# Hybrid HGRN2 and window-attention trunk: narrower stationary tiles for the near scores, fewer waits in the first passes, and an earlier copy of head 0's keys

**Trace summary.** The page is one execution under the profiler, slowest core; times in us unless marked ns, Lnnn a source line. Parts: engine busy times, 40 slices in busy tenths (PEclk is TensorE's granted clock), DMA queues, the critical chain, the costliest instruction groups (busy, mean ns, idle before and its releaser), DMA issues.

```text
span 362.5 us, 6427 instructions; the slowest of 8 cores (361.9 to 362.5 us)
## 1 busy us (share of the span) xinstructions
PE 351.2 (97%) x2054; PEld 290.3 (80%) x2054; DVE 253.6 (70%) x484; ACT 203.2 (56%) x322; POOL 9.3 (3%) x17
## 2 busy tenths in 40 slices
PE   8999999899999999999999999999999989999993
PEld 8777788788898888888888988898787865587672
DVE  2588699878695795577658557877459646887553
ACT  3677567638526725462654348364365348766742
POOL 2100130000000000000000000000000010000000
PEclk9999999999999999999999999999999999999999
DMA  6997173301311310132123013223307999940001
GB/s 130 308 303 261 59 177 143 118 9 52 116 61 59 118 58 2 58 116 61 57 63 113 3 59 118 58 59 116 117 3 211 323 317 348 336 149 2 2 0 58
DMA packets 13455, 42.74 MB, mean 118 GB/s; under 512 B 1280, under 2 KB 3216, under 8 KB 13296
## 3 DMA queue, kind: packets, MB, share of 16 engines
q1 hardware_dynamic: 12672, 39.35, 34.2%
q0 software_dynamic: 752, 2.99, 2.8%
HBM read 41.81 MB, written 0.52 MB: 117 GB/s over the span
## 4 chain that ended last, share of the span: by engine, by line
PE 87%; DVE 6%; issue 4%; ACT 2%; DVEq 1%; POOL 0%; ACTq 0%; POOLq 0%
PE ps L477 15%; PE ps L479 14%; PE ps L478 14%; PE ps L584 9%; PE ps L501 6%; PE ps L534 4%; PE ps L769 4%; PE ps L502 3%; PE ps L552 2%; PE ps L577 2%; PE ps L524 1%; PE ps L805 1%; PE ps L488 1%; PE ps L562 1%; PE ps L857 1%
## 5 line engine op out<-in xcount | busy, mean ns | idle before, releaser
L477 PE MATMUL ps<-h,w_hi 128*128 128x512 f32 x208 | 83.3, 400 | 0.0
L479 PE MATMUL ps<-h,w_lo 128*128 128x512 f32 x208 | 81.2, 390 | 0.0
L478 PE MATMUL ps<-h,w_hi 128*128 128x512 f32 x208 | 81.0, 390 | 0.0
L479 PEld LDWEIGHTS ps<-h,w_lo 128*128 128x128 f32 x208 | 39.0, 188 | 8.4
L477 PEld LDWEIGHTS ps<-h,w_hi 128*128 128x128 f32 x208 | 39.1, 188 | 7.7
L478 PEld LDWEIGHTS ps<-h,w_hi 128*128 128x128 f32 x208 | 39.1, 188 | 7.3
L1287 DVE TENSOR_TENSOR w_lo<-raw,w_hi 128x1024 fp32r<-128x1024 f32 x32 | 38.5, 1220 | 3.0 <-ACT w_hi L943 2.8
L501 PE MATMUL ps<-h,w_hi 128*128 128x384 f32 x128 | 38.7, 369 | 0.2 <-issue 0.2
L943 ACT CAST w_hi<-raw 128x1024 fp32r<-128x1024 f32 x33 | 34.2, 1041 | 1.2 <-PE ps L479 1.2
L502 PE MATMUL ps<-h,w_lo 128*128 128x192 f32 x128 | 32.1, 251 | 0.0
L584 PE MATMUL ps<-h,w_hi 128*128 128x512 f32 x96 | 24.8, 400 | 0.0
(11 more groups left out here) (261 smaller groups left out, 658.6 us busy)
## 6 DMA issues: line engine op xcount, KB each, us to landing
raw<-weights SPq DMA_DIRECT2D x37, 512.0 KB, 4.2
w_q<-weights SPq DMA_DIRECT2D x4, 1024.0 KB, 11.5
x_raw<-x_t SPq DMA_DIRECT2D x6, 512.0 KB, 11.1
raw<-weights SPq DMA_DIRECT2D x1, 2048.0 KB, 11.8
w_gate_late<-weights SPq DMA_DIRECT2D x1, 2048.0 KB, 21.5
w_out<-weights SPq DMA_DIRECT2D x1, 2048.0 KB, 28.0
w_q<-weights SPq DMA_DIRECT2D x1, 2048.0 KB, 14.5
raw<-weights SPq DMA_DIRECT2D x3, 384.0 KB, 10.1
```

The source lines that it names most:

```text
L477: pe.matmul(dst, w[0], v[0], start=start, stop=False)
L478: pe.matmul(dst, w[0], v[1], start=False, stop=False)
L479: return pe.matmul(dst, w[1], v[0], start=False, stop=stop)
```

**Starting point.**

| What | Before |
|---|---|
| Median of 3 runs | 365.23 us (365.0 to 365.26) |
| Profiled execution, its own time | 364.07 us |
| Span of its slowest core | 362.5 us (all cores 361.9 to 362.5) |
| Granted TensorE clock | 0.996 to 0.999 of full speed on all cores |
| TensorE matmuls busy | 351.2 us, 97% |
| VectorE, ScalarE, GpSimd busy | 253.6 us (70%), 203.2 us (56%), 9.3 us (3%) |
| Chain that ended last | PE 87%, DVE 6%, issue 4%, ACT 2% |
| ScalarE starts the gate logs of head 1 (L1008) | 61.00 us |
| Near-score matmuls (L552), each sub-chunk's 128x64 tile on a 128x16 operand | 192 records |
| First passes (L584) | 144 records, idle before them 0.9 us at 4 places |

**Computes.**

```python
proj = h @ w_in                                    # 1024 x 4096: q, f, i (values), gate
q_raw, f_raw, i_raw, gate = jnp.split(proj, 4, axis=-1)
...
log_f = jnp.logaddexp(jnp.log(lb), jnp.log1p(-lb) + jax.nn.log_sigmoid(f_pre))
k = (1.0 - lb) * jax.nn.sigmoid(-f_pre)
b = jnp.cumsum(log_f, axis=3)
...
scores = jnp.einsum('bhnisd,bhnicd->bhnisc', q_hat, k_hat)     # i: 4 sub-chunks of 16 queries
causal = jnp.asarray((pos[:, None] >= pos[None, :]).reshape(A_NSUB, A_SUB, CHUNK))
scores = jnp.where(causal, scores, 0.0)
o_intra = jnp.einsum('bhnisc,bhncv->bhnisv', scores, v)
...
u = jnp.einsum('bhncd,bhncv->bhndv', k_dec, v)                 # state update: keys by values
```

**Change tried.** Each near-score matmul takes only the key columns that VectorE writes, 16, 32, 48 or 64, and writes that many rows of the score bank; the memset of `k_near` and the waits on it go. In the first passes the wait on the rows of weights stands once for each row group and part, and the wait on `x` once for each row and part, instead of both in front of all 144 matmuls. On ScalarE the copy of head 0's turned keys stands ahead of the gate logs of head 1 instead of behind them.

```diff
-            pool.memset(k_near[:], 0.0).then_inc(S.buffers_set, 1)
             pool.memset(scores[:], 0.0).then_inc(S.buffers_set, 1)
...
                 if p == 0:
                     pe.wait_ge(S.rstd_ready, 1)
-                    pe.wait_ge(S.buffers_set, 3)
...
                     for i in range(NSUB):
-                        pe.matmul(score_ps[rows, c + i * SUB:c + (i + 1) * SUB], k_near[:, i, n],
+                        keys = SUB * (i + 1)
+                        pe.matmul(score_ps[rows.start:rows.start + keys, c + i * SUB:c + (i + 1) * SUB],
+                                  k_near[:, i, n, 0:keys],
                                   q_near[:, n * CHUNK + i * SUB:n * CHUNK + (i + 1) * SUB], start=True, stop=True)
...
             def early_pass(k, n, half, v_part, w_part):
                 c = TOKEN_HALVES[half]
-                pe.wait_ge(S.rows_lo if w_part else S.rows_hi, group_of(k) + 1)
-                pe.wait_ge(S.x_lo if v_part else S.x_hi, parts_of_x(k, half))
+                if n == 0 and not v_part and half == 0 and k == ROW_GROUPS[group_of(k)][0]:
+                    pe.wait_ge(S.rows_lo if w_part else S.rows_hi, group_of(k) + 1)
+                if n == 0 and not w_part and (half == 0 or k < HALVED_ROWS):
+                    pe.wait_ge(S.x_lo if v_part else S.x_hi, parts_of_x(k, half))
...
             high(BLK["g", 1])
+            keys_by_token(0)
             gate_logs(1)
-            keys_by_token(0)
             high(BLK["f", 2])
             keep_state(0)
...
-            dve.wait_ge(S.buffers_set, 4)
+            dve.wait_ge(S.buffers_set, 3)
```

**Outcome.** Slower: a run takes 1.2% more time than it did.

| What | Before | After |
|---|---|---|
| Median | 365.22 us | 370.12 us |
| Ratio, with its 95% interval | | 1.0123 (1.0099 to 1.0147) |
| Profiled execution: its time, span of its slowest core | 364.07, 362.5 us | 370.12, 368.6 us |
| Spans of the eight cores | 361.9 to 362.5 us | 364.6 to 368.6 us |

The cores, which used to end within 0.7 us of each other, now end up to 4.0 us apart, and even the fastest is 2.6 us later.

What follows compares the result with a forecast made beforehand. The prediction took TensorE, busy for 97% of the span, to bound the kernel. Gains of 0.6 (copy) + 1.0 (near scores) + 0.3 (first passes) = 1.9 us gave 363.3 us, range 361.6 to 364.9 us.

Steps and rivals of the forecast that it cites:

- what TensorE gains or loses in its own order: Whole kernel: what TensorE gains in its own order is kept unless it then meets a wait for another engine.
- The near scores: Near-score matmuls: mean load falls from 64 to 40 columns, 6 ns off each of 192, about 1.0 us gained.
- The worst case it named: Near scores: if a fixed cost of a matmul sets the pace of 41 ns each, nothing is gained.
- The earlier copy of head 0's keys: Before head 0's state matmuls: TensorE's 1.02 us wait goes, about 0.4 us is given back, 0.6 us stay.
- The give-back at head 0's square: Head 0's output square ends near 76.8 us, TensorE wants it near 76.4 us: about 0.4 of 1.0 us lost.
- The first passes: First 120 passes, 239 ns each against 228 ns for the last 24: mostly waiting for data, so 0.3 us gained.
- The strongest way to the other side: Head 1's later gate logs delay VectorE, longer TensorE waits in head 2, near scores keep 41 ns: about 366.0 us; slower: 0.06.

**Why the prediction was wrong.**

The main cause of the slower time is the narrowing of the near scores. With it alone, cores at full clock ended at 365.0 to 365.5 us instead of 362.1 us: 3.1 us. The near scores of a head went from 1.007 us to 1.469 us of TensorE, because within each chunk of 64 keys the stationary tile goes from up to 32 columns to over 32, which took 113 ns, and back for the next chunk, which took 139 ns, where a pass otherwise follows after 25 to 66 ns. The other part of the loss is overlap: with one width, chunks that write different halves of the score bank's partitions ran side by side, and with four widths in turn they no longer did. The same narrow matmuls ordered by width took 0.756 us a head, and seven of the kernel's eight cores then ended at 359.8 to 360.6 us. The Trainium skill, in the page "TensorEngine Tiling (Array Packing)", section "Key Properties", says that changing the tiling mode, as opposed to the tile, drains TensorE. The trace agrees as to the place: if tiles of up to 32 columns and tiles of 48 and 64 count as two modes, the gaps of 112 to 140 ns stand at each change of mode and nowhere else.

Step by step:

- **That what TensorE gains or loses in its own order is kept in the steady part: right.** From head 1 to head 7 the differences were those of the near scores alone: 190.74 us before, 193.46 us with narrow tiles, 189.18 us with them ordered by width, the same on each core within 0.04 us.
- **The near scores, predicted to gain 1.0 us and at worst nothing: wrong, and this step failed the forecast.** It priced a matmul by itself, by load or by a fixed cost, and then took 6 ns off each of 192. That narrow passes can follow each other faster was right (25 to 39 ns). It missed that the records before already overlapped between the two halves of the partitions, and that four widths in turn cost changes between neighbours. The worst case it named, an unchanged 41 ns, was not the worst: the mean became 61 ns.
- **The earlier copy of head 0's keys, predicted to keep 0.6 us: wrong.** Alone it lengthened the stretch from head 0's to head 1's near scores from 27.81 us to 28.61 us. The wait was read from the slowest core, 1.02 us; on most others it was 0.47 us, so there was half as much to win. The give-back at head 0's square was foreseen as 0.4 us and took back all 0.5 us that were won; a second one was not looked for, where head 1's values, copied by the same late ScalarE, hold up the turning of its keys and leave TensorE 0.8 us behind.
- **The first passes, predicted to gain 0.3 us: wrong in size and in what follows.** The step was that the last passes, at 228 ns with the same two waits before each, show a satisfied wait to cost little, and that the rest of the 239 ns must be waiting for data. It was not data: without the waits the passes start 226 to 227 ns apart with hardly an exception, and with them the mean is 239 to 241 ns on each of the eight cores, however late its x lands. So in this stretch the waits cost 12 to 14 ns a pass, though the same waits cost nothing before the last 13 passes (226 to 227 ns in both kernels); what makes the difference is open. With the fewer waits alone head 0's near scores came 1.0 us earlier in the median of the cores. But TensorE now reaches the mean of the squares of x up to 2 us before VectorE's sum is ready on cores whose x lands late. On the slowest core of the changed kernel it waited 1.91 us there, the clock then fell to 1.2 GHz from 39.5 us for 3.4 us, and head 0's near scores began 2.4 us later than before. The timeline of that core shows the wait, and the windows behind it (width, busy time of PE, PEld, DVE, ACT and POOL with counts, clock, DMA share and GB/s) the clock:

```profile
33.65 2.88 PE L586 MATMUL ps<-h,w_hi 128*128 128x512 f32 x12
38.44 2.75 PE L592 MATMUL ps<-acc,ones 128*128 128x512 f32 x4 [1.91 <-DVE acc L1295]
...
38.00:40.00 2.00, 1.56 (x3) 0.73 (x4) 1.60 (x4) 0.21 (x1) 0.00 (x0) 0.87 0.00 0
40.00:43.00 3.00, 3.00 (x7) 1.96 (x6) 1.03 (x7) 1.53 (x3) 0.00 (x0) 0.52 0.56 175
43.00:46.00 3.00, 3.00 (x14) 2.44 (x13) 1.09 (x1) 1.90 (x2) 0.00 (x0) 1.00 0.01 3
```

- The half-rate stretch itself costs about 3.4 / 2 = 1.7 us. With the mean put six passes later no such wait was left on the cores without a lower clock up to there; but x landed earlier in that execution, and the ratio to the kernel before, 1.0080 (1.0052 to 1.0109) on another chip, overlaps the 1.0123 (1.0099 to 1.0147) of the change, so that the move helps isn't shown.

Together for a core at full clock: 3.1 us for the near scores, 0.8 us for the copy, less 1.15 us for the passes is 2.75 us; the fastest cores measured 2.6 us. Core 0, the slowest, lost 6.2 us against itself before, 3.5 us more than that, from the wait for the sum and the clock. What the time shows is the slowest core, 4.9 us by the medians. In the four executions near 370 us the slowest core ended 2.6 to 4.9 us behind the fastest. How much of that each execution has depends on when x lands, and how often the clock falls after such a wait was not measured: cores 3 and 5 of the changed kernel waited 1.8 and 1.6 us and kept their clock. A late x comes without the fewer waits too: with the old waits and the narrow tiles ordered by width, one core's sum was ready only at 37.75 us and TensorE waited 1.05 us for it. What the fewer waits do is bring TensorE to the mean 1.2 us earlier, so that more cores wait.

The strongest way to the other side named in the prediction, later gate logs with waits longer than the one that went, came true in its size, 0.8 us, though by ScalarE's copy of head 1's values and not by VectorE in head 2. It is the smaller part of the loss beside the 3.1 us of the near scores.

**What to carry to other kernels.**

Small matmuls are priced in their sequence: read the gaps between starts of neighbours, and when tiles of several widths are used, put those of one width class (here up to 32 columns, and 48 and 64) together: 0.76 us against 1.47 us for the same work. A gain of TensorE ahead of a wait for data is only worth what the latest core's data allow, since the slowest core is the time; work put in front of the consumer of late data is worth trying, though its gain isn't shown here. Before a copy is moved ahead on an in-order engine, follow its delay to the second and third waiter, and read the wait to be won on all cores, not on the one whose page is shown.

**What the runs showed of the hardware.**

- A change of stationary width between 32 and 48 columns cost 113 ns and from 64 back to 16 columns 139 ns; from 16 to 32 the gap was 25 ns, from 48 to 64 it was 45 ns.
- With the narrow tiles ordered by width, two chunks that write different halves of the output partitions run side by side, out of program order; neighbouring passes of 16 streamed columns start 11 to 20 ns apart in most places, against 25 to 66 ns inside one half. The Trainium skill, in "TensorE: Matmul & The Clock Gate", section "Wait — 56ns, not 53.3ns?", says that starts never come closer than about 25 ns however little is streamed. The measurement differs where neighbours use different halves, and decides.
- Two waits in front of each of the first matmuls of 512 columns cost 12 to 14 ns a matmul (a mean of 239 to 241 ns from start to start on eight cores, against 226.7 ns without them on most); in front of the last 13 the same two waits cost nothing (226.6 ns). Why is open.
- With the fewer waits alone, TensorE's waits of 1.0 us were followed by a fall of the clock to 1.2 GHz for 3.4 us on two cores, and in the same execution not on two others. Waits of 1.6 and 1.8 us in the changed kernel were not followed by it; one of 1.91 us there, one of 2.1 us in the changed kernel with wide near scores, and one of 1.24 us with the narrow tiles ordered by width were.
